# First chunk's operands built behind slab 24, and two pieces of the short convolution on ScalarE

### What is the reference?

```python
proj = rmsnorm(x) @ w_in                      # 1792 columns for group A, then 3 * 512 for group B
# group A: z = p + (p_shift - p) * mu;  r, k, v, w, a, g from z
def step(S, inp):                             # delta-rule state, 8 heads of 64 x 64
    r_t, d_t, k_t, v_t, a_t, b_t = inp
    Sa = einsum('bhvk,bhk->bhv', S, a_t)
    S = S * d_t[:, :, None, :] + Sa[..., :, None] * b_t[..., None, :] + v_t[..., :, None] * k_t[..., None, :]
    return S, einsum('bhvk,bhk->bhv', S, r_t)
S, ys = lax.scan(step, S0, xs)
# group B: short gated convolution, 3 taps, causal, carried state of 2 columns
gate_b, gate_c, h_in = split(p_conv, 3)
conv_out = w[0]*ext[:, 0:T] + w[1]*ext[:, 1:T+1] + w[2]*ext[:, 2:T+2]   # ext = prev (2) then gate_c * h_in
y_b = gate_b * conv_out
x += concat(y_a, y_b) @ w_out                 # then cross attention, then the conv FFN
```

### Which lines change?

The first chunk's operand block gets another home, `Y`, the tile that held the convolution's work areas (`cb` and `tmp`) until then and later takes the recurrence's result. `prepare(0)` moves on TensorE from behind slab 25 to behind slab 24; `prepared(0)` on ScalarE and `k_grams(0)` on VectorE move with it, each between the handling of slab 24 and of slab 25, and a semaphore after the second gate tells ScalarE that the convolutions are done. In the convolution, the two carried columns are copied in and out by ScalarE, and the first tap, a multiplication of 512 columns by one value a partition, is done by ScalarE too; VectorE signals ScalarE after its product, does its share of the inverse, and only then adds the other two taps.

```diff
+        T4_of = [Y] + [T4[n % 2] for n in range(1, NC)]
...
# TensorE: chunk(n)
-                t4, i = T4[n % 2], n % 2
+                t4, i = T4_of[n], n % 2
...
# TensorE: one_block
                     if n == 12:
                         first_grams()
+                    if n == NIN - 2:
+                        prepare(0)
                 if sample:
                     select(2, 2)
-                prepare(0)
                 for n in range(NC):
                     chunk(n)
...
# ScalarE: prepared(n)
-                    act(T4[n % 2][:, p, :], psum[:, 4 + p, :]).then_inc(t4_out, 1)
+                    act(T4_of[n][:, p, :], psum[:, 4 + p, :]).then_inc(t4_out, 1)
...
# ScalarE: gate_c(j)
                     e.wait_ge(cb_free, c(cb_free))
+                    act(cb[:, j % 2, 0:2], ccarry[:, j, :])
                     act(cb[:, j % 2, 2:TB + 2], psum[:, 0, :]).then_inc(ach, 1)
...
                     e.wait_ge(slab_done[1], c(slab_done[1]))
                     split_w(1)
+                    e.wait_ge(v2a, c(v2a))
+                    act(tmp, cb[:, j % 2, 0:TB], scale=pcol("conv_w", j)).then_inc(a2v, 1)
+                    act(ccarry[:, j, :], cb[:, j % 2, TB:TB + 2])
...
# ScalarE: slabs 22 to 25
+                    if j == 2:
+                        e.wait_ge(v2a, c(v2a))
+                        prepared(0)
                 e.wait_ge(v2a, c(v2a))
-                prepared(0)
...
# VectorE: k_grams(n)
-                t4 = T4[n % 2]
+                t4 = T4_of[n]
...
# VectorE: conv(n)
-                    e.tensor_copy(v[:, 0:2], ccarry[:, n, :]).then_inc(vch, 1)
-                    e.wait_ge(vch, c(vch))
                     e.wait_ge(slab_done[0], c(slab_done[0]))
...
                     e.sem_inc(free[1], 1)
-                    e.tensor_copy(ccarry[:, n, :], v[:, TB:TB + 2])
-                    e.tensor_scalar(tmp, v[:, 0:TB], pcol("conv_w", n), None, ALU.mult).then_inc(vch, 1)
-                    e.wait_ge(vch, c(vch))
+                    e.sem_inc(v2a, 1)
+                    inverse_steps(range((5, 11, 16, 21)[n], (11, 16, 21, 26)[n]))
+                    e.wait_ge(a2v, c(a2v))
                     stt(tmp, v[:, 1:TB + 1], pcol("conv_w", n + 4), tmp, ALU.mult, ALU.add).then_inc(vch, 1)
...
                 for n in range(4):
                     conv(n)
-                    inverse_steps(range((5, 11, 16, 21)[n], (11, 16, 21, 26)[n]))
...
# VectorE: gates of slabs 22 to 25
                 for j in range(4):
                     gate(j)
                     if j == 0:
                         inverse_steps(range(26, Q - 1))
                         inverse_end()
+                    if j == 1:
+                        e.sem_inc(v2a, 1)
+                    if j == 2:
+                        k_grams(0)
                 e.sem_inc(v2a, 1)
-                k_grams(0)
```

### Where does the old version spend its time?

How to read it: one execution, slowest core, us unless ns; L and a number is a source line. 1 busy time by engine, 2 the same in 40 slices (tenths; PEclk the granted TensorE clock), 3 DMA queues, 4 the chain that set the end, 5 groups by cost and what they waited for, 6 DMA issues and landing times.

```text
span 3600.5 us, 49357 instructions
## 1 busy us (share of the span) xinstructions
PE 3433.0 (95%) x17978; PEld 2758.6 (77%) x17978; DVE 2157.6 (60%) x3400; ACT 1470.1 (41%) x2774; POOL 1855.3 (52%) x2298
## 2 busy tenths in 40 slices
PE   6899999999999999889999999999999999999998
PEld 5588778887778877777777887777777788778886
DVE  4375535677766524587667653456666665346666
ACT  3533435334563434333455344333335534343333
POOL 0365336666556153556556524455555662446664
PEclk9899999999999999999999999999999999999998
DMA  5220223364331122543433122222223312223332
GB/s 176 88 77 25 89 64 100 95 152 125 110 94 53 54 82 59 187 155 120 135 100 100 41 93 72 65 77 82 82 83 106 100 42 71 82 69 103 98 96 77
DMA packets 445695, 331.15 MB, mean 92 GB/s; under 512 B 18756, under 2 KB 404686, under 8 KB 442614
## 3 DMA queue, kind: packets, MB, share of 16 engines
q1 hardware_dynamic: 445454, 328.00, 29.7%
HBM read 306.43 MB, written 21.73 MB: 91 GB/s over the span
## 4 chain that ended last, share of the span: by engine, by line
PE 74%; DVE 18%; issue 3%; ACT 2%; DMA 2%; SPq 1%; DVEq 0%; POOL 0%; ACTq 0%
PE psum L764 70%; PE psum L768 3%; DVE xT L1874 2%; DVE ws L1874 2%; DVE gka L1874 1%; DVE kkn_y L1877 1%; DVE sev L2668 1%; DVE xlo L1874 1%; DMA wraw<-in_w_up 1%; DVE ffn_at L1877 1%; PE psum L964 1%; DVE stage L1874 1%; DVE cl L2370 0%; ACT ffn_at L1354 0%; DVE ffn_at L1874 0%
## 5 line engine op out<-in xcount | busy, mean ns | idle before, releaser
L650 POOL TENSOR_TENSOR wlo<-wraw,whi 128x256 fp32r<-128x256 f32 x1856 | 1661.4, 926 | 1520.1 <-ACT whi L1354 1516.7
L1354 ACT ACTIVATE whi<-wraw 128x1024 fp32r<-128x1024 f32 x472 | 499.5, 1058 | 1261.1 <-PE psum L764 1130.9
L764 PE MATMUL psum<-raw_hi,whi 128*128 128x512 f32 x1680 | 668.0, 398 | 13.2 <-ACT whi L1354 13.0
L764 PE MATMUL psum<-raw_lo,whi 128*128 128x512 f32 x1680 | 661.0, 393 | 0.0
L764 PE MATMUL psum<-xhi,whi 128*128 128x512 f32 x1344 | 543.1, 404 | 22.3 <-DVEq L2427 12.1
L764 PE MATMUL psum<-xlo,whi 128*128 128x512 f32 x1344 | 527.1, 392 | 0.0
L1877 DVE SCALAR_TENSOR_TENSOR ffn_at<-ffn_at,fcw 128x512 f32<-128x512 f32 x320 | 358.4, 1120 | 203.7 <-ACT ffn_at L1354 198.0
L764 PE MATMUL psum<-raw_hi,wlo 128*128 128x512 f32 x1680 | 417.3, 389 | 0.0
L1874 DVE TENSOR_TENSOR xT<-xT,psum 128x512 f32<-128x512 f32 x416 | 285.9, 687 | 180.5 <-PE psum L764 136.7
L764 PEld LDWEIGHTS psum<-raw_hi,whi 128*128 128x128 f32 x1680 | 317.3, 189 | 92.1 <-ACT whi L1354 14.3
L764 PEld LDWEIGHTS psum<-raw_lo,whi 128*128 128x128 f32 x1680 | 317.4, 189 | 68.5 <-issue 1.7
(11 more groups left out here) (344 smaller groups left out, 4738.7 us busy)
## 6 DMA issues: line engine op xcount, KB each, us to landing
wraw<-in_w_up SPq DMA_DIRECT2D x176, 512.0 KB, 3.8
wraw<-in_w_in SPq DMA_DIRECT2D x104, 512.0 KB, 3.9
wraw<-in_w_down SPq DMA_DIRECT2D x88, 512.0 KB, 3.6
wraw<-in_w_out SPq DMA_DIRECT2D x32, 512.0 KB, 3.6
wraw<-in_wq SPq DMA_DIRECT2D x32, 512.0 KB, 3.6
wraw<-in_wo SPq DMA_DIRECT2D x32, 512.0 KB, 3.6
kkn_y<-in_x_prompt SPq DMA_DIRECT2D x4, 2048.0 KB, 10.8
xT<-xT_scratch SPq DMA_DIRECT2D x4, 2048.0 KB, 8.2
```

The source lines that it names most:

```text
L650: ins = e.tensor_tensor(wlo[i][:, k, :], wraw[i][:, k, :], whi[i][:, k, :].bitcast(F32), ALU.subtract)
L764: return e.matmul(out, lhsT, rhs, start=start, stop=stop)
L1354: return e.activation(out, src, func, **k)
```

### How long did it take before?

| what | before |
|---|---|
| median of 3 runs | 3603.67 us |
| profiled execution, its own time | 3602.21 us |
| span of the profile | 3600.5 us |
| TensorE matmul busy | 3433.0 us (95%) |
| VectorE busy | 2157.6 us (60%) |
| ScalarE busy | 1470.1 us (41%) |
| GpSimd busy | 1855.3 us (52%) |
| mean granted TensorE clock | 0.987 |

### What was expected?

The prediction took TensorE to bound the kernel and summed 13 us (chain) - 3 (gate of slab 25) + 11.5 (late gates) + 8 (clock) = 29.5 us less, giving 3574 us, range 3566 to 3583 us.

### Did it help?

New time over old: 0.9913, so faster.

The kernel with the change takes 3570.49 us, the median of 4 runs (3569.12 to 3572.27), against 3602.8 us for the kernel before beside it (4 runs): a ratio of 0.9913, 95% interval 0.9897 to 0.9928, or 32.3 us less.

A forecast was written before the change was run, and what follows sets the result against it.

The forecast's parts named there:

- The chain ahead of chunk 0 leaves the path: 13 us: Behind the last slab, TensorE's 3.51 us idle gap goes as the chain runs during slab 25: about 13 us, four blocks.
- The gate of slab 25 gives 3 us back: Chunk 0 needs a bank freed by slab 25's gate: about 0.8 us lost a block, 3 us back.
- VectorE gives up enough that the late gates no longer hold TensorE: 11.5 us: Before slabs 24 and 25, work taken off VectorE makes its bank-freeing gates timely: 11.5 us of 12.1 us won.
- the 4.4 us forecast: VectorE gives up over 1.1 us in each of four convolutions, over 4.4 us against a gate 3.00 us late.
- the five waits: TensorE's waits before slabs 24 and 25 for VectorE's late bank-freeing gates, 12.1 us in total.
- ScalarE has the room: ScalarE can take over the copies and the multiplication that each convolution takes off VectorE; no size given.
- The strongest rival: ScalarE's wait for VectorE's product delays weights, holding TensorE 3.0 us in 16 convolutions: 48 us, about 3622 us; slower: 0.03.
- The clock: 8 us: Behind the gaps TensorE ran partly at 1.2 GHz; without them the clock should hold: about 8 us in four blocks.

The follow-up runs named there:

- the first filling: 28 matmuls of 128x128 whose result nobody reads, put on TensorE ahead of chunk 0 in the kernel before: 3610.79 us against 3603.43 us.

### Why was the prediction right, and where its sum was wrong?

Main cause: TensorE, which bounds the kernel, no longer stands still between the input projection and the recurrence, and so no longer runs behind that place at its lower clock. From the start of the triangular inverse to the first copy of chunk 0 the four blocks took 329.58 us before and 296.39 us after, 33.2 us less, and the kernel 32.3 us less (3602.8 to 3570.49 us). TensorE's idle time there, read from its waits, fell from 25.4 us (3.1, 6.5, 7.9 and 7.9 us by block) to 2.5 us; the low clock had cost an estimated 10.2 us more (length of each stretch times what its granted clock lacked to 1.00) and costs nothing now. 22.9 + 10.2 = 33.1 us. The sum fits better than the first block alone, where 3.1 + 3.4 us stand against 5.8 us measured.

The prediction was 3574 us, 29.5 us less, in a range of 3566 to 3583 us. Point by point:

- **The chain ahead of chunk 0 leaves the path: 13 us.** Right. The gaps of 3.1 to 3.5 us are gone in all four blocks. With this part of the change alone the kernel took 3582.8 us against 3603.43 us, and the masks were ready in time with VectorE as loaded as before.
- **The gate of slab 25 gives 3 us back.** Right in kind, too large: chunk 0 stops 0.48 us for the bank in three blocks and hardly at all in the first. Of the 0.69 us of the gate a part passes under the first two matmuls of the chunk, which use another bank.
- **VectorE gives up enough that the late gates no longer hold TensorE: 11.5 us.** The number came out near (waits of 12.1 us became 2.5 us, and those 2.5 hold the 1.5 us of the point above), but this step's reason is wrong, and that the number held is partly luck: the relief alone does not do it. With the convolution's edit alone the kernel was only 7.0 us faster. In the second block VectorE came to the gate of slab 22 3.4 us sooner (51.4 us after the start of the inverse instead of 54.8), less than the 4.4 us forecast but enough for the 3.00 us ahead of slab 24, which went. TensorE then waited 2.4 to 2.6 us ahead of slab 25 for the gate of slab 23: the end of the inverse lies between the two gates, and a slab takes 5.5 us. That distance was 7.2 us before and became 8.3 to 8.5 us. In the second block four small steps of the inverse, 0.22 to 0.25 us each before, took 0.63 to 0.82 us; they then fell into the time in which GpSimd makes the low part of a slab's weights. What removed this second wait in the full change is the building of the operands, 2.2 us of TensorE's work that now stands right there. The prediction summed the five waits as if each would shrink by VectorE's relief; it should have asked when the next gate comes.
- **So the two parts are worth more together.** Alone they gave 20.6 and 7.0 us, together 32.3 us. The intervals of these times are too wide to show the difference, but the four stretches show it: 18.6 and 7.1 us alone, 33.2 us together. It lies in the last three blocks. Of the 12.1 us of waiting for late gates, the operand part alone leaves 9.8 us (3.00 to 3.76 us ahead of slab 24) and the convolution's part alone 7.5 us (2.4 to 2.6 us ahead of slab 25), with low clock around them; both together leave 1.1 us. The first block shows the other side: there no gate was late before, and the operand part alone gave all of its gain (82.83 us for the stretch against 82.84 us).
- **ScalarE has the room.** Right. The strongest rival, that its wait for VectorE's product would hold up the conversion of the weights, did not come: TensorE's waits for converted weights are 15.7 us after and were 15.0 us before, none of them in the four stretches.
- **The clock: 8 us.** Right. The cause was tested apart from everything else: the kernel before, with nothing but 14 matmuls whose result nobody reads in the idle gap ahead of chunk 0, took 3595.45 us against 3603.53 us, with the clock at 1.00 where it had been 0.74 to 0.86, and the four stretches gave 7.7 us. The rows give 10.2 us, with 1.7 us ahead of slab 25 in the second block that the prediction did not name.

The Trainium skill says in "TensorE: Matmul & The Clock Gate", Part 1, that TensorE's default is the throttled state and that activity releases it. The filled gap agrees: the same chunk 0 at 1.00 behind useless work and at 0.74 to 0.86 behind none.

The order within the convolution, inverse ahead of the later taps, is worth nothing by itself (3604.41 us against 3603.43 us).

One reading of the two profiles misleads. From the last chunk of the second block to the start of the inverse in the third the kernel before took 732.0 us in its profile and the changed one 735.8 us, which looks like 3.8 us given back. TensorE's waits in it are the same, and the profiles of all the variants, the one with only the order changed (735.2 us) among them, have 734.8 to 736.4 us: the profile of before was the odd one. Its clock there was 0.99 against 0.98 after the change; what set it is not shown.

### What carries over to other kernels?

Where one engine bounds the kernel, look for work of its own that can be moved to the very place where it waits: 2.2 us of building, moved by one slab, hid a wait that taking work off the other engine had left standing one slab further on. Before adding up waits that have one cause, follow the causing engine to its next release and see whether the bound engine only arrives there sooner. And count an idle gap of TensorE as its length and the low clock behind it: here gaps of 3.1 to 3.5 us ahead of chunk 0, 13.3 us in all, cost 7.7 us more behind them.

### What did the runs show of the hardware?

The price of a gap is not fixed. With the convolution's edit alone the same gap of 3.33 us stands ahead of chunk 0 in the last three blocks, and the clock from the gate of slab 25 to the first copy of chunk 0 in the second, third and fourth was this:

```profile
1132.43:1142.41 9.98, 6.65 (x60) 6.49 (x59) 2.93 (x5) 6.50 (x14) 7.99 (x16) 1.00 0.01 2
...
2020.60:2032.23 11.63, 8.30 (x60) 8.14 (x59) 2.93 (x5) 6.56 (x14) 7.99 (x16) 0.85 0.00 0
2924.27:2934.26 9.99, 6.66 (x60) 6.50 (x59) 2.93 (x6) 6.51 (x14) 7.99 (x16) 1.00 0.00 0
```

Twice it stayed at 1.00 and once it was 0.85, about the 1.65 us by which that stretch is longer, though the stretch before it, with the wait ahead of slab 25, ran at 0.90 in all three. The 3.00 us wait ahead of slab 24 is no steadier: in the kernel before, the stretch around it ran at 0.88 in the second block and at 1.00 in the third and fourth, and with the operand part alone at 0.89 in all three. So a gap of 3.0 to 3.3 us only makes a dip possible, and one execution's dips should not be read as a rule.

A float32 matmul of 128x128 takes 0.22 us at the full clock and stands in the trace as two records of 0.11 us; whoever counts records as matmuls is off by two, as the first filling was.

The same small VectorE instruction can take three times as long in another place. A step of the inverse on 128x60 took 0.22 us in the kernel before, while GpSimd stood still, and 0.63 us after the change, while GpSimd subtracted (1112.25 to 1115.07 us); the steps behind that were quick again. In the second block of four traces (before, after, and either part alone) the slow steps between the two gates lie in GpSimd's subtraction and the quick ones outside it. No run moved GpSimd's work alone, so that it is the cause is likely, not shown.
